# Weight products pass by pass through every row block, and ScalarE's level 4 copy behind the k tile's last tap, in a two-layer decoder step

**Profile.** One profiled execution on the slowest core, in us unless ns is written; L12 is line 12 of the kernel. 1 busy time (PEld: TensorE's weight loads), 2 busy tenths in 40 slices (PEclk: granted clock), 3 DMA queues, 4 the chain that ended last, 5 costly groups with the idle time before them and its releaser, 6 DMA issues.

```text
span 1535.9 us, 29100 instructions
## 1 busy us (share of the span) xinstructions
PE 1478.6 (96%) x11792; PEld 1440.1 (94%) x11792; DVE 803.9 (52%) x1243; ACT 551.1 (36%) x905; POOL 118.4 (8%) x122
## 2 busy tenths in 40 slices
PE   6899999999999999998999999999999999999997
PEld 5889989999999999998998889998999999999997
DVE  5555555444344334566766666766444433443443
ACT  4233223422222222455446555445442222221234
POOL 4000152100000000220000000000020000000002
PEclk8999999999999999999999999999999999999998
DMA  6333413754455332233133222223223332332322
GB/s 169 87 97 97 124 31 93 209 188 124 147 172 172 96 92 82 84 94 78 36 80 86 70 71 56 60 72 83 84 83 96 88 99 87 93 97 85 94 79 87
DMA packets 242709, 150.57 MB, mean 98 GB/s; under 512 B 5116, under 2 KB 238225, under 8 KB 242340
## 3 DMA queue, kind: packets, MB, share of 16 engines
q1 hardware_dynamic: 240992, 145.06, 32.7%
q0 software_dynamic: 1312, 4.26, 1.0%
q10 hardware_dynamic: 332, 0.24, 0.1%
HBM read 140.20 MB, written 26.50 MB: 109 GB/s over the span
## 4 chain that ended last, share of the span: by engine, by line
PE 88%; DVE 6%; ACT 3%; issue 2%; DMA 1%; ACTq 0%; DVEq 0%
PE acc L673 54%; PE acc L934 9%; PE acc L734 5%; PE aux L1026 4%; PE aux L769 1%; PE aux L1095 1%; PE aux L792 1%; PE aux L1012 1%; ACT s_in L1411 1%; PE aux L1007 1%; PE aux L1072 1%; PE acc L974 1%; PE aux L1017 1%; PE acc L894 1%; DVE y L1998 1%
## 5 line engine op out<-in xcount | busy, mean ns | idle before, releaser
L1635 DVE TENSOR_TENSOR w_lo<-w_raw,w_hi 128x1024 fp32r<-128x1024 f32 x200 | 254.3, 1271 | 127.1 <-ACT w_hi L1238 121.0
L1238 ACT ACTIVATE w_hi<-w_raw 128x1024 fp32r<-128x1024 f32 x200 | 209.6, 1048 | 168.1 <-PE acc L673 144.9
L673 PE MATMUL acc<-h_hi,w_hi 128*128 128x260 f32 x1472 | 193.2, 283 | 3.8 <-ACT h_hi L1250 2.9
L673 PE MATMUL acc<-h_lo,w_hi 128*128 128x260 f32 x1472 | 194.4, 284 | 1.8 <-DVE h_lo L1642 1.8
L673 PE MATMUL acc<-h_hi,w_lo 128*128 128x260 f32 x1472 | 192.9, 283 | 0.0
L673 PEld LDWEIGHTS acc<-h_hi,w_hi 128*128 128x128 f32 x1472 | 183.2, 188 | 4.8 <-ACT h_hi L1250 3.3
L673 PEld LDWEIGHTS acc<-h_lo,w_hi 128*128 128x128 f32 x1472 | 184.4, 190 | 2.9 <-DVE h_lo L1642 2.8
L673 PEld LDWEIGHTS acc<-h_hi,w_lo 128*128 128x128 f32 x1472 | 183.9, 190 | 0.0
L673 PE MATMUL acc<-g_hi,w_hi 128*128 128x260 f32 x896 | 123.1, 285 | 4.0 <-ACT w_hi L1238 3.6
L2220 POOL TENSOR_TENSOR ssum<-ssum,sq 128x520 f32<-128x520 f32 x40 | 56.3, 1409 | 893.9 <-issue 778.8
L673 PE MATMUL acc<-g_lo,w_hi 128*128 128x260 f32 x896 | 120.9, 282 | 0.0
(11 more groups left out here) (328 smaller groups left out, 2079.6 us busy)
## 6 DMA issues: line engine op xcount, KB each, us to landing
w_raw<-in_w_ffn_gate SPq DMA_DIRECT2D x44, 512.0 KB, 3.9
w_raw<-in_w_ffn_up SPq DMA_DIRECT2D x44, 512.0 KB, 3.8
w_raw<-in_w_ffn_down SPq DMA_DIRECT2D x32, 512.0 KB, 4.1
w_raw<-in_w_in_c SPq DMA_DIRECT2D x32, 512.0 KB, 4.3
w_raw<-in_w_in_a SPq DMA_DIRECT2D x16, 512.0 KB, 4.1
w_raw<-in_w_ffn_down SPq DMA_DIRECT2D x16, 384.0 KB, 3.3
w_raw<-in_w_out_a SPq DMA_DIRECT2D x8, 512.0 KB, 4.0
s_in<-in_state_gdn SPq DMA_DIRECT2D x8, 512.0 KB, 4.2
```

What stands on the lines that cost most here:

```text
L673: last = nc.tensor.matmul(acc[:, 2 * pair + b, 0:TH], w[:, slot, k * P:(k + 1) * P], x[:, k, b * TH:(b + 1) * TH], start=part == 0 and k == 0,
L1238: nc.scalar.activation(w_hi[:, slot], w_raw[:, slot], ACT.Copy).then_inc(w_hi_made, 1)
L1635: nc.vector.tensor_tensor(w_lo[:, slot], w_raw[:, slot], w_hi[:, slot].bitcast(F32), ALU.subtract).then_inc(w_lo_made, 1)
```

**Old kernel.**

- median of 3 runs: 1532.94 us (1532.66 to 1537.74)
- profiled execution, its time and its span: 1537.74 us, 1535.9 us
- PE busy: 1478.6 us, 96% of the span
- DVE, ACT, POOL busy: 803.9, 551.1, 118.4 us
- PE's share of the chain that ended last: 88%, of which L673 (`product`) 54% and L934 (`product_sixth`) 9%
- mean granted clock of TensorE: 0.972 of full speed
- PE's waits for ScalarE's `o_ln` before the outer products (L1095): 10.0 us, 6 times, longest 1.8
- ScalarE's copy of a level's product (128x256): 0.38 us each

**Task.**

```python
# 512 prompt tokens and 8 sample tokens, D_MODEL 1024, FFN_HIDDEN 2816, float32
xp = x_prompt; xs = x_sample
for layer in range(2):
    h = rmsnorm(x, norm_mix[layer])
    y = even_mixer(h) if layer == 0 else gdn_mixer(h)    # each begins with h @ w_in, ends with @ w_out
    x = x + y
    h = rmsnorm(x, norm_ffn[layer])
    x = x + (silu(h @ w_gate) * (h @ w_up)) @ w_down
y = rmsnorm(x, norm_final)

# gdn_mixer: h @ w_in_c, a convolution of 4 taps on q, k and v with silu, l2norm of q and k, and per head
tinv = triangular_solve(eye + lmat, eye)                 # lmat strictly lower triangular, one for each chunk
# then the delta rule over the chunks, and a gated rmsnorm
```

**Patch.** Three edits. `product` takes its three passes one after the other, each through all row blocks, where before it left the last row block of all three passes to the end if its operands were still being made. The first product of the DeltaNet layer is made by `product_sixth`, in the same order, with the same waits. In ScalarE's turns, `level(4)` (the copy of level 4's product) stands behind `last_tap` of the k tile and no longer ahead of it.

```diff
@@ product
-                passes = ((w_hi, xh, hi_at), (w_hi, xl, lo_at), (w_lo, xh, None))
-                early = kt - 1 if hi_at else kt
-                for part, ks in [(part, range(early)) for part in range(3)] + [(part, range(early, kt)) for part in range(3)]:
-                    w, x, ready = passes[part]
-                    if part == 2 and 0 in ks:
+                for part, (w, x, ready) in enumerate(((w_hi, xh, hi_at), (w_hi, xl, lo_at), (w_lo, xh, None))):
+                    if part == 2:
                         pe.wait_ge(w_lo_made, n + 1)
-                    for k in ks:
+                    for k in range(kt):
                         if ready:
                             pe.wait_ge(*ready(k))
@@ product_sixth
                 for k in range(4 * (j % 2), 4 * (j % 2) + 4):
+                    if isinstance(n, int) and n == N_IN_C and j < 4:
+                        pe.wait_ge(*normed(2)["hi_at" if j < 2 else "lo_at"](k))
@@ the first product of the DeltaNet layer
-            product(N_IN_C, 0, KD, h_hi, h_lo, **normed(2))
+            for j in range(6):
+                product_sixth(N_IN_C, 0, j)
@@ ScalarE, turn(it)
-                level(4)
                 if g_on:
                     if a_on:
                         wait(ga["dve"], "kn", ha)
                     last_tap(G, "k", 1, it, n0 + 1)
+                level(4)
                 if b_on:
                     decayed(hb)
```

**After the run.** Slower: a run takes 1.5% more time than it did.

The changed kernel takes 1554.8 us (1554.22 to 1564.06), the kernel before 1532.8 us in the same comparison: 1.0151 times as long, 95% interval 1.0107 to 1.0195, so 22.0 us slower by the medians. The forecast was 1547 us, with a range that ended at 1554.

The account below looks back on a forecast made before the run. The prediction took TensorE, busy 96% of the span, to bound the kernel wherever the change acts. Its terms, 6.1 + 4.4 + 4.4 = 14.9 us, of which it took 14, gave 1547 us, range 1541 to 1554.

Parts of the forecast that it names:

- Waits put into TensorE's stream are paid in full: Feed-forward stages: TensorE's stream has hardly a gap, so an added wait costs its full length; gate to down 6.1 us.
- three norms: Norm to product: TensorE waits 1.3 us for the last block of h_hi, at three places, 3.9 us.
- the very first product: The kernel's very first product, at the start: some 0.5 us of added waiting.
- the rows at 1210 us: Gate to down: first down product starts at 1210.2, last g_hi block ready at 1212.67, so TensorE waits about 0.85 us.
- Level 4: about 0.4 us in each of six turns, and some 2 us in turn 1, 4.4 us: DeltaNet turns: the copy behind the tap starts T 2.8 us later, much absorbed by TensorE's idle time; 4.4 us remain.
- the sum: Level 4's cost: about 0.4 us in each of six turns plus some 2 us in one, 4.4 us.
- Turn 1: The DeltaNet turn with no outer product to absorb the later level 4 copy: some 2 us.
- If the later copy costs nothing, the time stays at about 1536: Rival: waits fill slack given back at waits for converted weights, later copy free; about 1536 us, no separate chance.

**Why the prediction was right in direction and too small in size.**

**The main cause.** The kernel became 22.0 us slower (1554.8 against 1532.8 us, ratio 1.0107 to 1.0195). In each turn (one head's share of the DeltaNet layer) ScalarE copies a product for the next matmul of TensorE, called T here. The change puts the copy of level 4 behind the tap, ScalarE's first step of the convolution, and the tap waits for `zc`, which VectorE makes. Moving that copy costs 18.5 us when done alone (16.5 by the medians), and the new order of the passes 10.9 us alone (11.6); the two add up within the interval of the whole, at its upper end. The price of the moved copy is mostly not the waiting itself but TensorE at the lower of its two clocks, 1.2 instead of 2.4 GHz. The mean granted clock over all executions shows it:

| kernel | executions | mean clock | time at half clock, us |
|---|---|---|---|
| before | 17 | 0.978 | 69 |
| only the passes changed | 4 | 0.978 | 69 |
| only the copy moved | 4 | 0.969 | 96 |
| both, the changed kernel | 5 | 0.969 | 96 |
| copy moved, 96 extra matmuls | 10 | 0.977 | 70 |

The last column is an estimate, twice the missing share of the clock times the span. Moving the copy adds 27 us at half clock; if TensorE is busy in them, that is half as much lost, some 14 us of the 16.5 to 18.5. In turns 2 to 7, in single profiled executions:

| kernel | length, us | PE busy | PE idle | turns with half clock behind a wait | and behind 2-column matmuls |
|---|---|---|---|---|---|
| before | 279.9 | 266.3 | 13.6 | 2 | 4 |
| only the passes changed | 277.2 | 261.6 | 15.6 | 3 | 1 |
| only the copy moved | 288.0 | 270.9 | 17.0 | 6 | 4 |
| both, the changed kernel | 288.2 | 272.8 | 15.4 | 6 | 5 |
| copy moved, 96 extra matmuls | 275.7 | 271.9 | 3.8 | 0 | 3 |
| copy not moved, 96 extra matmuls | 275.9 | 271.9 | 3.9 | 0 | 4 |
| copy moved, zc scaled earlier | 267.9 | 263.7 | 4.1 | 0 | 4 |

The execution of the first row was the slowest of its kernel. When the copy is moved, idle time grows by 3.4 us against it and by 1.4 against the second row, while the same matmuls take 4.6 and 9.3 us longer. The stretches behind a wait are what the moved copy adds: all six turns have one, where the kernels with the copy in its old place have two or three.

**"Waits put into TensorE's stream are paid in full": borne out by the size, with the parts uneven.** They were sized at 6.1 us for six places where a down product follows gate and up, 3.9 for three norms, and 0.5 at the start, 10.5 in all. With the passes alone the kernel was 10.9 us slower (7.8 to 13.9). Behind gate and up the waits are there one by one: 0.68 us four times and 1.17 twice. The first pass is 0.95 us longer with the wait of 0.68 (2.86 instead of 1.91) and 1.44 longer with that of 1.17, 6.7 us in all. The norms were sized too high: 3.32 - 1.91 = 1.4 us at the first DeltaNet product, as forecast, but 0.5 at the second feed-forward block, where 0.20 us was waited and VectorE had no weight split ahead of the addition. The first feed-forward block shows no wait, and the very first product no added time. So the passes read in the trace give 8.6 us, and some 2 of the 10.9, within its interval, belong to no place that was read. Two readings were careless. 1212.67 - 1210.2 - 1.67 is 0.80 us of waiting and not 0.85, and 1.28 and not 1.35 where there are six row blocks. And the rows at 1210 us that the forecast called the first down product read `h_hi`, so they are a gate or up product inside the loop. The true one starts at 1233.16 in the trace of before and its last block is ready at 1235.63, the same 2.47 us later, so the size stood.

**"Level 4: about 0.4 us in each of six turns, and some 2 us in turn 1, 4.4 us": the step that failed.** It measured 16.5 to 18.5 us. The copy does come later, T does wait, and the idle time ahead of the outer products does absorb it; the chain was read rightly. With TensorE kept occupied by extra matmuls in both kernels, a turn at full clock is 45.35 us with the copy in its old place and 45.60 in the new, 0.25 us of chain. What the sum left out is the clock: two short idle times (0.73 and 1.76 us in the turn that was read) became one of 2.56 (1.9 to 2.7 over the six turns), and durations taken from a turn at full clock no longer held. In the changed kernel the clock is granted at 0.56 of full speed over the 3.4 us behind that wait, and eight matmuls take 2.08 us for 1.21. Turns 1 to 7 had a mean clock of 0.95 before and 0.92 after; at half speed for (1 - 0.95) x 2 of 315.8 us and (1 - 0.92) x 2 of 329.7 us, that is 32 and 53 us, 21 more. Such time does half the work, so it costs 10.5; TensorE's busy time rose by 9.9. The Trainium skill, TensorE: Matmul & The Clock Gate, section Terms, puts the penalty at the throttled time times one less the clock's ratio. The trace agrees, 10.5 by that rule against 9.9. The same page, section A second HAM failure mode: psum-queue depth-cycling, says that short idle times between groups of matmuls can make the clock go back and forth. Here the longest wait of this kind was 2.7 us.

**Shown by undoing it.** With 16 matmuls of no use in each of turns 2 to 7, an estimated 11.5 us of work in all, the kernel with the moved copy was 12.3 us faster (1534.57 against 1546.9 us), and the clock in those turns 0.96 to 1.00 instead of 0.93 to 0.96. The difference between copy moved and not moved, both with these matmuls, is then 0.5% (1.0024 and 0.9975 of before), 7.5 us, and turn 1, which got no extra matmuls, accounts for 5.4 of it as measured alone. That leaves about 2 us for six turns, as the sum had it, against 13.1 (18.5 - 5.4) without them: about 11 us are the clock's in these turns. By the medians it is none against 10. The intervals are 2 to 3 us wide on either side.

**Turn 1.** Forecast at 2 us. With the copy moved in turn 1 alone the kernel was 5.4 us slower (2.0 to 8.6) and the turn 39.34 us, where it was 35.90 to 36.96 in the three profiles with the copy in its old place. It has no outer product to absorb the wait of 2.0 us. Its clock was 0.87, but 0.86 to 0.90 with the copy in its old place, so this turn's profile doesn't show that the rest of the 5.4 us is the clock's.

**"If the later copy costs nothing, the time stays at about 1536": refuted.** The later copy cost 16.5 us at least, and the wait for converted weights gave nothing back: its sum was 3.6 us before and 3.9 after.

What stays open: why the clock falls behind one wait and not behind another. In turns 2 to 7 of these profiles, with that of the copy moved in turn 1 alone, waits of 1.4 to 1.8 us were followed by half clock in 8 of 18 turns, waits of 1.9 to 2.7 us in 12 of 12, and waits of 0.8 us or less in none. There is also the second kind of stretch, while TensorE is busy, some 10 us earlier in a turn and behind sixteen matmuls of 2 columns (902.0 to 905.4 us in the changed kernel, clock 0.53). Level 3 falls into it, eight matmuls in 1.80 instead of 1.00 us, and `zc` starts 10.2 us behind the start of those matmuls where it was 8.7. But the kernel before has this kind in four of six turns and the kernel with the moved copy in four as well, and the extra matmuls hardly change it, so it doesn't carry the difference between them. No run took the 2-column matmuls away.

**What to carry to other kernels.**

When a wait is moved or joined to another, ask for the granted clock of the stretch behind it, not only whether the idle time was there anyway: 1.4 to 3.4 us more idle time in TensorE's stream came with 4.6 to 9.3 us more busy time for the same matmuls here, once it lay in one piece of about 2.6 us. A profile is one execution, and its clock differs from the next one's; compare the mean clock of all executions. A fixed order of work on an in-order engine is a dependency too: the copy that TensorE waits for should not stand behind a tap that waits for VectorE, and where it must, bring forward what the tap waits for (with `zc` scaled 2 us earlier the kernel with the moved copy was 7.7 us faster than the kernel before the change). Keep as much ready work ahead of a late operand as it takes to arrive: 42 matmuls (5.0 us) covered 2.5 to 2.9 us, 14 (1.7 us) did not.

**What the runs showed of the hardware that was not expected.**

- Granted clock about half for 3.4 us behind 2.6 us of idle TensorE; eight matmuls of a sixth took 2.08 us there and 1.21 elsewhere.
- Behind waits of 1.4 to 1.8 us it was at half in 8 of 18 turns. It was also at half in some turns while TensorE was busy without a gap, each time behind sixteen matmuls of 2 columns (four of six turns in the kernel before).
- 96 more matmuls made the kernel with the moved copy 12.3 us faster (1534.57 against 1546.9 us).
- One kernel's turns 2 to 7 differ by up to 2.8 us in length (45.35 at a clock of 1.00, 48.18 at 0.93) with the same instructions, so a row read from one turn holds for turns at its clock only.
